# The late tokens' last residual add moved into accumulating stores from GpSimd's queue

## What was changed

In the late half the adds to the residual are gone from GpSimd and VectorE. Once the residual of the late tokens is final (after the second block's attention part) and the last weight slab has been issued, SyncE stores its eight tiles of 128x256 to the output. When two neighbouring tiles of the last product are scaled, GpSimd issues one transfer of 256 KB that adds them onto the output in HBM (`accum_op=ALU.add`), four in all, after it has waited for those eight stores to land. The stores of the late half from SyncE's and ScalarE's queues are gone. The early half is as before.

```diff
--- before.py
+++ after.py
@@ -121,7 +121,7 @@
     _add += _a
 ADDS = {name: a for name, _, a in NORMS}
 SQUARES = {name: n for name, n, _ in NORMS}
-BY_POOL = {"mlp_post_2": (0, 1, 2, 4, 5, 6), "mlp_post_2_b": (0, 1, 2, 4, 5)}
+BY_POOL = {"mlp_post_2": (0, 1, 2, 4, 5, 6)}
 HALVED = ("attn_post", "post_2", "mlp_post_2")
 EARLY, LATE = slice(0, S // 2), slice(S // 2, S)
 PARTS = (EARLY, LATE)
@@ -564,6 +564,8 @@
         self.act_step = new("act_step")
         self.dve_step = new("dve_step")
         self.out_stored = new("out_stored")
+        self.late_stored = new("late_stored")
+        self.late_added = new("late_added")
         self.forget_in = new("forget_in")
         self.part_ready = new("part_ready")
         self.part_kept = new("part_kept")
@@ -718,14 +720,14 @@
 
             return slice(0, P) if h < FX_H - 2 else head_rows(h % 2)
 
-        def wait_added(eng, c, k):
-
-            by_pool = [BY_POOL[name] for name in ("mlp_post_2", "mlp_post_2_b")]
-            if k in by_pool[c]:
-                eng.wait_ge(sem.pool_added, c * len(by_pool[0]) + by_pool[c].index(k) + 1)
+        def wait_added(eng, k):
+
+            by_pool = BY_POOL["mlp_post_2"]
+            if k in by_pool:
+                eng.wait_ge(sem.pool_added, by_pool.index(k) + 1)
             else:
-                by_dve = [n for n in range(KD) if n not in by_pool[c]]
-                eng.wait_ge(sem.h_done, H0["mlp_post_2"] + c * (KD - len(by_pool[0])) + by_dve.index(k) + 1)
+                by_dve = [n for n in range(KD) if n not in by_pool]
+                eng.wait_ge(sem.h_done, H0["mlp_post_2"] + by_dve.index(k) + 1)
 
         block = ctx.enter_context(nc.Block())
 
@@ -818,13 +820,14 @@
             load_pairs(again, NSLABS // 2 * 2)
             for n in range(NSLABS // 2 * 2, NSLABS):
                 load_one(n)
+            sp.wait_ge(sem.h_done, H0["post_2_b"] + KD)
             for k in range(KD):
-                wait_added(sp, 0, k)
+                sp.dma_start(out[k * P:(k + 1) * P, LATE], h_sb[:, k, LATE]).then_inc(sem.late_stored, 16)
+            for k in range(KD):
+                wait_added(sp, k)
                 sp.dma_start(out[k * P:(k + 1) * P, EARLY], h_sb[:, k, EARLY]).then_inc(sem.out_stored, 16)
-            for k in range(0, KD, 2):
-                wait_added(sp, 1, k)
-                sp.dma_start(out[k * P:(k + 1) * P, LATE], h_sb[:, k, LATE]).then_inc(sem.out_stored, 16)
-            sp.wait_ge(sem.out_stored, 2 * 16 * KD)
+            sp.wait_ge(sem.out_stored, 16 * KD)
+            sp.wait_ge(sem.late_added, 16 * (KD // 2))
 
         @block.gpsimd
         def _(pool):
@@ -883,10 +886,14 @@
 
             for p in range(FX_H // 2):
                 picked(p)
-            for name, part_ in (("mlp_post_2", EARLY), ("mlp_post_2_b", LATE)):
-                for k in BY_POOL[name]:
-                    pool.wait_ge(sem.y_scaled, Y0[name] + k + 1)
-                    nc.gpsimd.tensor_tensor(h_sb[:, k, part_], h_sb[:, k, part_], tiles[:, k, part_], ALU.add).then_inc(sem.pool_added, 1)
+            for k in BY_POOL["mlp_post_2"]:
+                pool.wait_ge(sem.y_scaled, Y0["mlp_post_2"] + k + 1)
+                nc.gpsimd.tensor_tensor(h_sb[:, k, EARLY], h_sb[:, k, EARLY], tiles[:, k, EARLY], ALU.add).then_inc(sem.pool_added, 1)
+            pool.wait_ge(sem.late_stored, 16 * KD)
+            for k in range(0, KD, 2):
+                pool.wait_ge(sem.y_scaled, Y0["mlp_post_2_b"] + k + 2)
+                rows = out[k * P:(k + 2) * P, LATE].rearrange("(k p) n -> p k n", p=P)
+                pool.dma_start(rows, tiles[:, k:k + 2, LATE], accum_op=ALU.add).then_inc(sem.late_added, 16)
             pool.wait_ge(sem.bias_loaded, 16)
 
 
@@ -2124,9 +2131,6 @@
                 act.wait_ge(sem.ssum_done, ADD0["mlp_post_2"] + KD - 1)
                 nc.scalar.activation(tiles[:, SQ + 1, part_], tiles[:, KD - 1, part_], ACT.Square).then_inc(sem.sq_done, 1)
                 root(name, D)
-            for k in range(1, KD, 2):
-                wait_added(act, 1, k)
-                act.dma_start(out[k * P:(k + 1) * P, LATE], h_sb[:, k, LATE]).then_inc(sem.out_stored, 16)
 
 
 
@@ -3001,7 +3005,7 @@
                     if c == 0 and k == 6:
                         last_sum(1, LATE)
                     stt(tiles[:, k, part_], tiles[:, k, part_], col("ln_mlp_post_2", k), factor[:, part_], ALU.mult, ALU.mult).then_inc(sem.y_scaled, 1)
-                    if k not in BY_POOL[name]:
+                    if c == 0 and k not in BY_POOL[name]:
                         dve.wait_ge(sem.y_scaled, Y0[name] + k + 1)
                         tt(h_sb[:, k, part_], h_sb[:, k, part_], tiles[:, k, part_], ALU.add).then_inc(sem.h_done, 1)
                     if c == 0 and k == KD - 1:
```

## The computation

```python
def rmsnorm(x, g):
    xf = x.astype(jnp.float32)
    y = xf * lax.rsqrt(jnp.mean(xf * xf, axis=-1, keepdims=True) + EPS)
    return (y * g.astype(jnp.float32)).astype(x.dtype)

# second_block, last part
        x = x + rmsnorm(mix @ w_out[l], ln_attn_post[l])
        h = rmsnorm(x, ln_mlp_pre[l])
        u = jnp.square(jax.nn.relu(h @ w_up[l]))      # w_up: 1024 x 4096
        x = x + rmsnorm(u @ w_down[l], ln_mlp_post[l]) # w_down: 4096 x 1024
    return x
```

## Where the time went without the edit

| | before |
|---|---|
| time, median of 3 runs | 1291.41 us (1290.32 to 1291.64) |
| time of the profiled execution | 1290.76 us |
| its span in the profile | 1289.0 us |
| TensorE busy | 1270.6 us (99%) |
| VectorE busy | 767.8 us (60%) |
| ScalarE busy | 549.4 us (43%) |
| GpSimd busy | 42.6 us (3%) |
| granted TensorE clock, mean | 0.998 |
| moved by DMA | 120.98 MB, 94 GB/s |

### Its profile

How to read it: one execution, slowest core, us unless ns; L and a number is a source line. 1 busy time by engine, 2 the same in 40 slices (tenths; PEclk the granted TensorE clock), 3 DMA queues, 4 the chain that set the end, 5 groups by cost and what they waited for, 6 DMA issues and landing times.

```text
span 1289.0 us, 17444 instructions
## 1 busy us (share of the span) xinstructions
PE 1270.6 (99%) x6386; PEld 1073.0 (83%) x6386; DVE 767.8 (60%) x1242; ACT 549.4 (43%) x920; POOL 42.6 (3%) x49
## 2 busy tenths in 40 slices
PE   9999999999999999999999999999999999999997
PEld 7888887988888888888888888888998888888886
DVE  6777885566444443323685896797868422455334
ACT  5646765444222223323564654577443222222221
POOL 4010000000000000000000000000000000000002
PEclk9999999999999999999999999999999999999999
DMA  5232103123222223233233322423122322222332
GB/s 198 83 131 82 34 34 115 50 66 98 98 93 93 97 93 130 98 112 99 99 96 116 99 82 84 122 74 115 50 65 83 101 95 97 98 98 96 99 98 82
DMA packets 37420, 120.98 MB, mean 94 GB/s; under 512 B 4584, under 2 KB 6760, under 8 KB 37360
## 3 DMA queue, kind: packets, MB, share of 16 engines
q1 hardware_dynamic: 35744, 116.93, 27.8%
q0 software_dynamic: 896, 2.64, 0.7%
q10 hardware_dynamic: 720, 0.59, 0.1%
HBM read 112.79 MB, written 2.11 MB: 89 GB/s over the span
## 4 chain that ended last, share of the span: by engine, by line
PE 94%; DVE 4%; ACT 1%; issue 1%; ACTq 0%; DVEq 0%
PE bank L904 28%; PE bank L906 28%; PE bank L905 28%; PE bank L1005 2%; PE bank L1098 1%; PE bank L1425 1%; DVE tiles L2144 1%; DVE arena L2147 1%; PE bank L1143 1%; DVE probsT L2144 0%; DVE tiles L2147 0%; PE bank L1127 0%; PE bank L1385 0%; DVE arena L2144 0%; PE bank L1384 0%
## 5 line engine op out<-in xcount | busy, mean ns | idle before, releaser
L2144 DVE TENSOR_TENSOR w_lo<-raw_slab,w_hi 128x1024 fp32r<-128x1024 f32 x198 | 243.5, 1230 | 269.1 <-ACT w_hi L1543 268.1
L904 PE MATMUL bank<-u_hi,w_hi 128*128 128x512 f32 x824 | 322.9, 392 | 0.0
L906 PE MATMUL bank<-u_hi,w_lo 128*128 128x512 f32 x824 | 321.0, 390 | 0.0
L905 PE MATMUL bank<-u_lo,w_hi 128*128 128x512 f32 x824 | 320.9, 389 | 0.0
L1543 ACT ACTIVATE w_hi<-raw_slab 128x1024 fp32r<-128x1024 f32 x198 | 208.8, 1055 | 184.0 <-PE bank L906 179.5
L904 PE MATMUL bank<-arena,w_hi 128*128 128x512 f32 (+1 forms) x692 | 261.0, 377 | 2.2 <-DVE arena L2144 1.0
L905 PE MATMUL bank<-arena,w_hi 128*128 128x512 f32 (+1 forms) x692 | 259.2, 375 | 0.0
L906 PE MATMUL bank<-arena,w_lo 128*128 128x512 f32 (+1 forms) x692 | 259.2, 375 | 0.0
L906 PEld LDWEIGHTS bank<-u_hi,w_lo 128*128 128x128 f32 x824 | 154.7, 188 | 32.6
L904 PEld LDWEIGHTS bank<-u_hi,w_hi 128*128 128x128 f32 x824 | 154.8, 188 | 31.6 <-issue 0.9
L905 PEld LDWEIGHTS bank<-u_lo,w_hi 128*128 128x128 f32 x824 | 154.8, 188 | 30.5
(11 more groups left out here) (274 smaller groups left out, 1466.3 us busy)
## 6 DMA issues: line engine op xcount, KB each, us to landing
raw_slab<-in_stream SPq DMA_DIRECT2D x198, 512.0 KB, 3.4
aside_raw<-in_stream SPq DMA_DIRECT2D x8, 512.0 KB, 5.1
arena<-arena SPq DMA_DIRECT2D x32, 128.0 KB, 2.3
residual<-in_xT SPq DMA_DIRECT2D x8, 256.0 KB, 6.9
out_hT<-residual SPq DMA_DIRECT2D x12, 128.0 KB, 1.7
arena<-forget_rows SPq DMA_DIRECT2D x8, 128.0 KB, 2.5
early<-decay_rows POOLq DMA_DIRECT2D x2, 256.0 KB, 3.9
arena<-decay_rows POOLq DMA_DIRECT2D x2, 256.0 KB, 5.7
```

The source lines that it names most:

```text
L904: pe.matmul(o, ws[0], xs[0], start=first, stop=False)
L905: pe.matmul(o, ws[0], xs[1], start=False, stop=False)
L906: return pe.matmul(o, ws[1], xs[0], start=False, stop=last)
L2144: return nc.vector.tensor_tensor(o, a, b, op)
```

## Measured

The edit hardly moved the run time (+0.41%).

| | before | after |
|---|---|---|
| time, median | 1291.07 us (1290.32 to 1292.37, 6 runs) | 1296.52 us (1295.14 to 1297.68, 6 runs) |
| ratio to before, 95% interval | | 1.0041 [1.0031, 1.0051] |
| time of the profiled execution | 1290.76 us | 1297.01 us |
| its span | 1289.0 us | 1295.2 us |
| VectorE busy | 767.8 us | 765.3 us |

The kernel became slower by 0.41%, about 5.3 us. The 6.2 us between the two profiled spans hold 1.3 us that arose far ahead of the change (shown at the end), so the tail is measured from its own start: from the first late scale to the end of the span it was 1289.0 less 1281.85 = 7.15 us before and is 1295.2 less 1283.14 = 12.06 us after, 4.9 us more.

What follows compares the result with a forecast made beforehand. TensorE was taken to set the pace until near 1282 us, then a VectorE tail: 1.5 us gained, 2.4 us given back, 0.9 us slower, taken as 1.2 us. Forecast 1292.6 us, range 1290.6 to 1296.0 us.

Steps and rivals of the forecast that it cites:

- a tail behind TensorE's last matmul: Kernel's end: TensorE sets the pace until near 1282 us, then a short VectorE chain; only that tail is touched.
- the chain: VectorE's end, 1281.85 to 1286.60 us: eight scales and three adds of 0.56, 0.42 and 0.44 us, which the change removes.
- The stores ahead: Eight late residual stores before the tail: they fall where the queue is idle and cost nothing.
- A gain over 0.2%: Whole time: a gain of 2.6 us is out of reach; even a landing of 1.8 us would give only 1.5 us.
- the landing of the last transfer: Kernel's end: 4.2 us from issue, landing at 1289.4 us, against 1.8 us for the stores; 2.4 us given back.
- whether GpSimd's issues would queue up behind each other: GpSimd in the tail: 0.54 us per issue, under the 0.86 us of two scales, so no queueing.
- the strongest way to the other side: Tail: half the rate of stores or 6.0 us landing, transfers queued, about 1295 us; slower had chance 0.32.
- The last issue: Tail: the last transfer can be issued at 1285.2 instead of 1286.7 us, 1.5 us sooner.
- the close of the kernel: From the last landing at 1288.5 us to the end of the span at 1289.0 us: 0.5 us.
- the queue itself and not the accumulation: Rival in the experiments, tail: GpSimd's queue costs the time whatever its transfers do; plain stores stay near 1296 us.

## Afterwards

### Why the prediction was wrong

**The main cause.** The change made the kernel slower by 0.41% (5.3 us) because the four transfers that add onto the output keep the 16 DMA engines at work for 7.1 us, from the first packet to the last, where plain stores of the same megabyte from SyncE's queue took 3.2 us. They start to move data 3.3 us after the first late scale (the first of VectorE's eight scales of the late tokens), and nothing is left to hide them. Turned into plain stores on the same queue, with nothing else changed, they took the kernel to 1291.61 us, against 1290.59 us for the kernel before on that chip, and the tail behind the first late scale from 12.06 to 8.19 us. The accumulation, with the one packet per row that it goes in, is worth 3.9 us of the tail.

**Two limits in these 3.9 us.** GpSimd also takes longer to issue an accumulating transfer: the last issue ended 6.43 us after the first late scale, and 4.39 us with plain stores. With rows of half the length and the issues as long as before, the tail was 10.06 us and the data landed 2.2 us behind the last issue, so there the issues set the end. The engines' work is what the end hangs on first; without it the issues would have held the tail at about 10 us all the same.

**The sum, term by term**, all from the first late scale to the end of the span. The kernel before took 7.15 us. Without the adds, and with stores from SyncE's queue, it was 5.88 us (1.3 us gained). With the same stores from GpSimd's queue it was 8.19 us (2.3 us lost). With the accumulation it was 12.06 us (3.9 us lost). That makes 4.9 us, close to the 5.3 us of the times.

**What held.** The end is a tail behind TensorE's last matmul, and nothing upstream changed by design. The adds came off the chain: the eight scales took 3.22 us in one piece, and the last one ended 1.06 us sooner after the first one's start, where 1.0 us was forecast. The stores ahead are free: put alone into the kernel before, they gave 1291.06 us, ratio 1.0003 [0.9994, 1.0012]. A gain over 0.2% was out of reach, since even the cheapest store behind the shorter chain gave 1.0 us, ratio 0.9993 [0.9984, 1.0002].

**The step that failed** is the landing of the last transfer, put at 4.2 us from copies on GpSimd's queue that took 3.5 to 6.0 us. It took 7.0 us. Two things are in this: one such transfer alone lands in 4.2 us (measured with the other three left out), and the three ahead of it add 2.8 us. The prediction took a figure for one transfer and never asked whether the engines could keep up. The data were due every 0.8 us in portions of 256 KB, and each took 7.1 / 4 = 1.8 us of all engines. It did ask whether GpSimd's issues would queue up behind each other, and its answer, no, was wrong too: the ends of the four issues lie 1.22 us apart (4.95 less 1.28, over 3), more than the 0.8 us of two scales, and the last issue took 2.67 us where it takes 1.26 us alone. That the alone figure is 4.2 us to the digit is luck, since the copies it came from add nothing.

The prediction had the right mechanism as the strongest way to the other side: half the rate of stores, each transfer queued behind the one before, the last landing near 1292 us and a time about 1295 us. It gave 0.32 to slower. That is what came, and even this case was 1.5 us short of 1296.52 us.

**Smaller terms.** The last issue was to start 1.5 us sooner after the first scale and started 1.12 us sooner (3.76 instead of 4.88 us). The last scale was 1.06 us sooner, but GpSimd began the issue only 0.54 us after its end (0.62 us with a single transfer and nothing ahead of it), where ScalarE's queue had taken 0.12 us behind the last add. And the close of the kernel, from the last landing to the end of the span, was put at 0.5 us as before (0.4 us in the trace) and took 1.3 us. Together with 2.8 us for the landing these make up the 4.0 us by which the tail was underestimated (4.9 less 0.9 us).

**What the rivals said.** If the queue itself and not the accumulation had been the cause, plain stores on it would have stayed near 1296 us; they didn't, though the queue does cost 2.3 us. If the issues on GpSimd alone had set the end, halving the length of each row would have changed nothing, for the issues stayed at 1,276 to 2,667 ns; but the last landing fell from 7.0 to 4.9 us and the time to 1293.97 us. Nor did the size of one transfer matter: eight of 128 KB instead of four of 256 KB, the last issue started 1.2 us and ended 1.7 us later, gave 1296.03 us and a tail of 12.21 us.

The Trainium skill (Collectives: The Full Stack, section "The bandwidth ceiling: the fold count and why AG ≠ RS ≠ AR") says of the adding transfers of a collective that the add itself is free and the second source read halves the rate. These runs agree with the size, a little on the dear side: 1.05 MB took 7.1 us against 3.2 us, 148 GB/s instead of 328 GB/s, 2.2 times. That a second read is the reason, no run here shows. The fit of the Trainium skill for a transfer on GpSimd's queue (DMA: Bandwidth & Descriptors, section "Anatomy of one DMA"), 2.0 us and the bytes over 436 GB/s, gives an estimate of 2.6 us for 256 KB; the plain ones measured 2.6 to 3.1 us, and one accumulating transfer alone 4.2 us.

**Left open.** Whether GpSimd's issues are longer because of the add or because each row goes in a packet of its own: the plain stores on that queue differ in both. And why the close takes longer in the kernels whose last transfers come from GpSimd's queue, 0.9 to 1.3 us from the last landing against 0.4 us. SyncE waits 1.1 us at the closing barrier in the changed kernel and with plain stores on that queue, 0.6 us with a single accumulating transfer, and 0.2 us with SyncE's own stores. GpSimd's closing drain ends 0.7 us after the last landing in the changed kernel, so it fills most of this time; what it waits for isn't shown.

### What to carry to other kernels

An accumulating transfer is no free add: here its bytes took the DMA engines 2.2 times as long as plain stores, and its issues held GpSimd longer. So it can pay only where enough time lies behind it for its bytes to drain, not in the last microseconds. Where several transfers end a kernel, compare the time that the engines need for all their bytes, and the issuing engine for all their issues, with the time in which they are handed over, before taking the latency of one. A sum of packet times is not a busy time: look whether its share passes 1.00 before calling it one. And ask first what the work taken away was worth: here 1.3 us of adds, less than the 2.3 us that the slower queue costs alone.

### What the runs showed of the hardware

- Accumulating 1.05 MB of float32 rows of 1 KB from SBUF onto HBM took 7.1 us from the first packet to the last, plain stores from SyncE's queue 3.2 us. One packet goes per row: its record is 119 ns long on average for 1 KB and 78 ns for 512 B, and these records overlap. The packets of plain stores add up to 50 or 51 engine-us per 1.05 MB, both in 1,088 packets of up to 1 KB from SyncE's queue and in 320 packets from GpSimd's queue, which put four rows in one.
- An accumulating issue of 256 KB kept GpSimd for 1.26 us when alone, a plain one for 0.73 us. Accumulating issues in a row overlap: four started within 2.3 us, took 1.28 to 2.67 us each and ended 1.22 us apart. Half as many bytes per row left their times as they were.
- The start of a kernel is as uncertain as the whole effect that was looked for. Against the kernel before, the splits of the weights ran 0.8 us ahead in the run with plain stores on GpSimd's queue and 1.2 us behind in the one on SyncE's; the offset was there by 45 us and stayed within 0.1 us of that up to the last slab.
- In the profile of the changed kernel another 1.6 us arose at 195 us, far from the change: the granted clock fell to half for about 3 us, in a stretch where TensorE had just been idle for most of a microsecond. The same stretch of the kernel before, with the same matmuls and an idle stretch as long, kept 1.00. This is that stretch after, 194 to 199 us (window, length, busy us of each engine with counts, granted clock, DMA share, GB/s):

```profile
194.00:195.00 1.00, 0.04 (x2) 0.07 (x1) 0.96 (x4) 0.69 (x3) 0.00 (x0) 1.00 1.03 328
195.00:196.00 1.00, 1.00 (x3) 0.79 (x4) 1.00 (x3) 0.25 (x2) 0.00 (x0) 0.68 0.98 393
196.00:197.00 1.00, 1.00 (x4) 0.77 (x3) 0.69 (x3) 0.00 (x0) 0.00 (x0) 0.50 0.95 361
197.00:198.00 1.00, 1.00 (x6) 0.80 (x5) 0.00 (x0) 0.03 (x1) 0.00 (x0) 0.50 0.98 397
198.00:199.00 1.00, 1.00 (x7) 1.00 (x7) 0.42 (x1) 0.36 (x1) 0.00 (x0) 0.62 0.97 397
```

The clock went from 2.4 to 1.2 GHz and back, and matmuls of 512 columns took 0.63 us instead of 0.39 us. A difference of a microsecond between two profiled spans is no evidence for a change at the end; the same tail measured from its own first instruction is.
